# Loading x in two halves behind the fifth weight unit, and folding its squares by halves

**Profiler page.** How to read it: one execution, slowest core, us unless ns; L and a number is a source line. 1 busy time by engine, 2 the same in 40 slices (tenths; PEclk the granted TensorE clock), 3 DMA queues, 4 the chain that set the end, 5 groups by cost and what they waited for, 6 DMA issues and landing times.

```text
span 719.8 us, 12247 instructions; the slowest of 8 cores (711.6 to 719.8 us)
## 1 busy us (share of the span) xinstructions
PE 627.4 (87%) x4586; PEld 542.1 (75%) x4586; DVE 561.5 (78%) x1323; ACT 368.1 (51%) x757; POOL 90.5 (13%) x133
## 2 busy tenths in 40 slices
PE   7899999999999999999999999999999995523233
PEld 5799998978888856989899999999998763211011
DVE  2689998999999987777746999999877774684443
ACT  3664453577877737447446565655466741310001
POOL 2020030000000000000210000000000033434420
PEclk9899999999999999999999999999999999555555
DMA  8675589635354166974655778897788759999995
GB/s 237 196 207 181 183 218 282 173 111 169 111 137 137 59 209 206 261 217 146 203 174 178 215 225 261 254 273 229 209 252 270 213 161 320 327 343 335 336 341 180
DMA packets 39418, 157.28 MB, mean 219 GB/s; under 512 B 4928, under 2 KB 5408, under 8 KB 34880
## 3 DMA queue, kind: packets, MB, share of 16 engines
q1 hardware_dynamic: 26976, 96.22, 44.9%
q0 software_dynamic: 12384, 60.29, 26.0%
HBM read 155.28 MB, written 0.16 MB: 216 GB/s over the span
## 4 chain that ended last, share of the span: by engine, by line
PE 60%; DMA 16%; DVE 14%; ACT 5%; issue 2%; POOL 2%; SPq 1%; POOLq 0%; DVEq 0%; ACTq 0%
PE bank L461 11%; DMA arena<-in_euv,arena 9%; PE bank L454 7%; PE bank L455 6%; PE bank L456 6%; PE bank L463 5%; PE bank L882 5%; DMA ring_raw<-in_stream 4%; PE bank L495 4%; DVE ring_lo L1750 4%; DVE arena L1826 3%; PE bank L883 2%; ACT arena L1414 2%; DMA arena<-in_late 2%; DVE arena L2373 1%
## 5 line engine op out<-in xcount | busy, mean ns | idle before, releaser
L1750 DVE TENSOR_TENSOR ring_lo<-ring_raw,ring_hi 128x1024 fp32r<-128x1024 f32 x167 | 203.1, 1221 | 53.9 <-ACT ring_hi L1270 53.2
L1270 ACT ACTIVATE ring_hi<-ring_raw 128x1024 fp32r<-128x1024 f32 (+1 forms) x179 | 176.9, 996 | 77.6 <-DMA ring_raw<-in_stream 36.8
L454 PE MATMUL bank<-operand_parts,ring_hi 128*128 128x256 f32 (+1 forms) x536 | 157.0, 293 | 6.4 <-DVE ring_lo L1750 5.3
L455 PE MATMUL bank<-operand_parts,ring_hi 128*128 128x256 f32 (+1 forms) x536 | 152.2, 284 | 0.0
L456 PE MATMUL bank<-operand_parts,ring_lo 128*128 128x256 f32 (+1 forms) x536 | 152.0, 284 | 0.0
L461 PE MATMUL bank<-operand_parts,ring_hi 128*128 128x416 f32 x416 | 126.9, 370 | 0.2 <-DVE ring_lo L1750 0.2
L454 PEld LDWEIGHTS bank<-operand_parts,ring_hi 128*128 128x128 f32 x536 | 103.6, 193 | 15.5 <-DVE ring_lo L1750 9.8
L463 PE MATMUL bank<-operand_parts,ring_lo 128*128 128x208 f32 x416 | 107.1, 257 | 0.0
L455 PEld LDWEIGHTS bank<-operand_parts,ring_hi 128*128 128x128 f32 x536 | 103.7, 193 | 0.5 <-issue 0.2
L456 PEld LDWEIGHTS bank<-operand_parts,ring_lo 128*128 128x128 f32 x536 | 103.7, 193 | 0.0
L1826 DVE SCALAR_TENSOR_TENSOR arena<-arena 128x256 f32<-128x256 f32 x240 | 100.9, 478 | 1.5 <-ACT arena L1362 0.9
(11 more groups left out here) (394 smaller groups left out, 1054.0 us busy)
## 6 DMA issues: line engine op xcount, KB each, us to landing
ring_raw<-in_stream SPq DMA_DIRECT2D x178, 512.0 KB, 4.7
arena<-in_late POOLq DMA_DIRECT2D x32, 512.0 KB, 7.6
arena<-bias_rows POOLq DMA_DIRECT2D x8, 384.0 KB, 4.7
arena<-in_memT SPq DMA_DIRECT2D x4, 256.0 KB, 6.5
arena<-in_xT SPq DMA_DIRECT2D x1, 1024.0 KB, 14.0
arena<-in_xr POOLq DMA_DIRECT2D x1, 1024.0 KB, 14.0
arena<-in_w POOLq DMA_DIRECT2D x2, 512.0 KB, 17.9
arena<-in_memT POOLq DMA_DIRECT2D x1, 1024.0 KB, 5.7
```

Source lines behind the costliest of these rows:

```text
L454: pe.matmul(out, wh, xh, start=start, stop=False, **kw)
L455: pe.matmul(out, wh, xl, start=False, stop=False, **kw)
L1270: act.activation(w_hi[:, slot, 0:n], raw[:, slot, 0:n], ACT.Copy).then_inc(hi_ready, 1)
L1750: dve.tensor_tensor(w_lo[:, slot, 0:n], raw[:, slot, 0:n], (raw if n == 1 else w_hi)[:, slot, 0:n].bitcast(F32), ALU.subtract)\
```

**Starting point.**

| what | value |
|---|---|
| time, median of three runs | 721.85 us (721.19 to 722.03) |
| time of the profiled execution | 721.63 us |
| its span, slowest of 8 cores (core 0) | 719.8 us (cores 711.6 to 719.8) |
| TensorE busy | 627.4 us, 87% of the span |
| VectorE busy | 561.5 us, 78% |
| ScalarE busy | 368.1 us, 51% |
| mean granted TensorE clock, core 0 | 0.919 |
| x load: size, issue to landing | 1024.0 KB, 14.0 us |
| weight unit: size, median issue to landing | 512.0 KB, 4.7 us |

**Task.**

```python
D_MODEL = 1024; SEQ = 256; MEM_LEN = 256

def rms_norm(x, g):
    xf = x.astype(jnp.float32)
    y = xf * lax.rsqrt(jnp.mean(xf * xf, axis=-1, keepdims=True) + EPS)
    return (y * g.astype(jnp.float32)).astype(x.dtype)

def hybrid_mixer(h, w_in, ...):
    (u_conv, q, kc, vc, ks, vs, kw, vw, g_nsa_heads, g_conv, g_attn) = jnp.split(
        h @ w_in, SPLIT_POINTS, axis=-1)
    ...

def cross_attention(h, mem, wq, wkv, wo):
    k, v = jnp.split(mem @ wkv, 2, axis=-1)
    ...

def first_block(x, mem, norm_mix_g, w_in, ...):
    h = rms_norm(x, norm_mix_g[l])
    x = x + hybrid_mixer(h, w_in[l], ...)
    h = rms_norm(x, norm_x_g[l])
    x = x + cross_attention(h, mem, xq_w[l], xkv_w[l], xo_w[l])
    ...
```

**Change tried.** x is loaded by two transfers of four chunks each, issued right after unit 4 instead of one transfer issued ahead of unit 3. ScalarE squares each half when it lands, with the rounding of units 3 and 4 ahead of that. VectorE folds each half to one chunk by itself (two additions for each half, instead of three in all). TensorE adds the two folded chunks with two products into one bank, and does so after unit 4 instead of after unit 3. The indices of the semaphores that count squares follow.

```diff
--- before.py
+++ after.py
@@ -279,7 +279,8 @@
         bank_free = [sem(f"bank_free{b}") for b in range(8)]
         act_seq, dve_seq, pool_seq = sem("act_seq"), sem("dve_seq"), sem("pool_seq")
         consts_in = sem("consts_in")
-        x_in, mem2_in, mem_in = sem("x_in"), sem("mem_reloaded"), [sem(f"mem_quarter{k}") for k in range(4)]
+        x_in = [sem(f"x_half{k}") for k in range(2)]
+        mem2_in, mem_in = sem("mem_reloaded"), [sem(f"mem_quarter{k}") for k in range(4)]
         first_half_landed = sem("first_unit_first_half_landed")
         onehot_in = sem("onehot_in")
         w1_in = sem("w1_in")
@@ -565,8 +566,10 @@
 
             def norm_columns(k, b=3):
                 take(b, ("norm", k))
-                pe.wait_ge(squares_added, 1)
-                pe.matmul(bank[b][:, 0:S], ones[:], sq[:, 0, :], start=True, stop=True).then_inc(norm_sum, 1)
+                for half in range(2):
+                    pe.wait_ge(squares_added, half + 1)
+                    m = pe.matmul(bank[b][:, 0:S], ones[:], sq[:, half * HALF_C, :], start=half == 0, stop=half == 1)
+                m.then_inc(norm_sum, 1)
 
             def spread(k, b=3):
                 pe.wait_ge(row_diag, 1)
@@ -603,10 +606,9 @@
                 else:
                     project_cols(U["xk"] + n, 4 + cj % 4, ("xk", n), O_MEM if n == 2 else None, last=n == 5)
                 cj += 1
-                if n == 3:
+                if n == 4:
                     pe.wait_ge(init, 2)
                     norm_columns(N_MIX)
-                if n == 4:
                     pe.wait_ge(onehot_in, 32)
                     take(2, "brow")
                     pe.matmul(bank[2][0:NH, :], relb[0:32], onehot[0:32], start=True, stop=True).then_inc(brow_done, 1)
@@ -749,7 +751,7 @@
                 take(t, ("xv1", t))
             raw_row_unit(U["xv1"], 0, 0)
             take(5, "cvar")
-            pe.wait_ge(squares_added, 2)
+            pe.wait_ge(squares_added, 3)
             pe.matmul(bank[5][:, 0:S], ones[:], hf[:, 0, :], start=True, stop=True).then_inc(conv_var, 1)
             for j in range(1, 4):
                 raw_row_unit(U["xv1"], j, 0)
@@ -1125,13 +1127,15 @@
                     half = slice(k * D // 2, (k + 1) * D // 2)
                     sp.dma_start(raw[:, 0, half], stream[0][:, half]).then_inc((first_half_landed, landed[0])[k], 16)
             for u in range(1, RING):
-                if u == RING - 1:
-                    sp.dma_start(xT, xT_d).then_inc(x_in, 16)
                 load(u, u, False)
             for u in range(RING, UNITS):
                 if u - RING in RAW:
                     sp.wait_ge(unit_done, u - RING + 1)
                 load(u, u % RING, True)
+                if u == RING:
+                    for half in range(2):
+                        c = slice(half * HALF_C, (half + 1) * HALF_C)
+                        sp.dma_start(xT[:, c, :], xT_d[:, c, :]).then_inc(x_in[half], 16)
 
 
             for j in range(GROUPS):
@@ -1183,7 +1187,7 @@
                     pool.dma_start(z[kv][0:HD, odd:G:2, :], src[r, :, :]).then_inc(z_in[kv], 16)
                     pool.dma_start(z[kv][HD:P, odd:G:2, 0:S - 1], src[r, :, 1:S]).then_inc(z_in[kv], 16)
             bias_rows(1)
-            pool.wait_ge(norm_sq, 1)
+            pool.wait_ge(norm_sq, 2)
             pool.wait_ge(norm_out, KC)
             pool.dma_start(xr, xr_d).then_inc(rows_in, 16)
             for kv in range(2):
@@ -1342,9 +1346,14 @@
                 act.activation(a_hi[:, c, :], hf[:, c, :], ACT.Copy).then_inc(opnd_hi, 1)
             hi_to(2)
             hi_to(RING - 1)
-            act.wait_ge(x_in, 16)
-            act.activation(sq, xT, ACT.Square).then_inc(norm_sq, 1)
+            hi_to(RING)
             for j in range(6):
+                if j == 1:
+                    hi_to(RING + 1)
+                if j in (1, 2):
+                    c = slice((j - 1) * HALF_C, j * HALF_C)
+                    act.wait_ge(x_in[j - 1], 16)
+                    act.activation(sq[:, c, :], xT[:, c, :], ACT.Square).then_inc(norm_sq, 1)
                 if j == 5:
                     normed_operand(O_MIX, 0)
                 copy_cols("xk", j, kx[:, j, :])
@@ -1794,8 +1803,11 @@
                 after(dve.tensor_tensor(v[:, 0:2, :], v[:, 0:2, :], v[:, 2:4, :], ALU.add))
                 dve.tensor_tensor(v[:, 0, :], v[:, 0, :], v[:, 1, :], ALU.add).then_inc(squares_added, 1)
 
-            dve.wait_ge(norm_sq, 1)
-            squares_sum(sq)
+            for half in range(2):
+                dve.wait_ge(norm_sq, half + 1)
+                v = sq[:, half * HALF_C:(half + 1) * HALF_C, :]
+                after(dve.tensor_tensor(v[:, 0:2, :], v[:, 0:2, :], v[:, 2:4, :], ALU.add))
+                dve.tensor_tensor(v[:, 0, :], v[:, 0, :], v[:, 1, :], ALU.add).then_inc(squares_added, 1)
             dve.wait_ge(onehot_in, 32)
             dve.memset(brow[0:NH, 0:S], FAR).then_inc(brow_sb, 1)
             dve.wait_ge(consts_in, 48)
```

**Outcome.** Change in run time: +0.31%.

The changed kernel is slower. Over 16 runs of each, its median is 723.83 us against 721.88 us, and the ratio is 1.0031 with a 95% interval of 1.0018 to 1.0044, that is 1.3 to 3.2 us. (Executions in which one die ran at a lower clock than the other were left out of the ratio; on the three chips of the experiments nearly every execution was of this kind, so the times there, 760 to 768 us, are compared only with the kernel before on the same chip, and three single ones of 789 to 795 us are left out.)

A forecast was written before the change was run, and what follows sets the result against it. The prediction took the kernel, where the change acts, to be bound first by loads, then by TensorE. Its terms, -2.2 - 1 + 1.2 = -2.0 us, gave 719.8 us, range 717.0 to 722.3.

The forecast's parts named there:

- Unit 3 early, no wait, full clock: Unit 3 split before TensorE finishes unit 2 near 21.2 us; before, 2.99 us idle, then clock 0.50 from 24 us.
- The reciprocal of the norm 2.2 us earlier: After the norm's second product and root, the reciprocal starts near 28.7 us instead of 30.89: a term of -2.2 us.
- A smaller load brings units 0 and 1 forward by 1 us: At the start, less to load may bring units 0 and 1 forward: a term of -1 us.
- The 11.2 us from the reciprocal to the last operand chunk stay: VectorE and ScalarE work from 30.89 to 42.09 us, pacing units 6 and 7, keeps its length of 11.2 us.
- A new wait of some 3 us ahead of unit 6: TensorE idles there: unit 5 gives about 4 us of work against about 7 us for reciprocal, low parts and first chunks.
- 1 to 2 us lost to the half clock behind the new wait: On some cores the clock may fall after unit 6's wait, giving back 1 to 2 us; +1.2 in the sum.
- The product of the norm one unit later: The norm's product on TensorE follows unit 4, ending near 27.2 us, leaving only unit 5 between norm and unit 6.
- The gain should reach the end: The summed -2.0 us should carry to the kernel's end, as TensorE is over 90% busy for most of the span.
- The way to the other side: x's halves late, norm waits, half clock on units 6 and 7 of the slowest core: 723.5 us; slower had 0.12.

**Why the prediction was wrong.**

**The main cause of the outcome.** The changed kernel issues x behind unit 4, and unit 4 waits for a slot, until TensorE is done with unit 0. So x's issue moved from about 5 us (4.7 to 7.0) to 12.7 to 17.1 us, and 1024 KB of x now stand ahead of unit 5 in the queue. On the four cores of the profile where x was issued last (the late cores; the other four are the early ones), unit 5 was rounded 4.0 us later than before (28.52 against 24.56 us in the mean), though it was issued at the same time (19.40 against 19.44 us). The root of the norm, which stands in ScalarE's program 3.96 us behind that rounding, came late with it, and so did the reciprocal, by 3.9 us. The kernel's time is that of its slowest core. On the two further chips where the changed kernel ran beside the kernel before, the mean of its eight cores moved by only +0.4 and +0.2 us, and the time by +1.7 and +1.9 us: over a microsecond of the loss is spread between the cores, and not work of all of them. This part is shown by experiment. All four runs with x behind that wait had the slowest core further above the mean of its die than the kernel before (+0.9 to +1.4 us), and all five with x issued free of it had not (-0.3 to +0.1 us). That the root follows unit 5 is read from the traces (7 of the 8 cores of the changed kernel). And x's second half held unit 5 nearly as much as unit 5's own landing: its square ended only 0.3 to 1.3 us ahead of that rounding on the four late cores. A kernel with another order in ScalarE's program was not tried.

**Taking the wait away is not enough.** With x issued free of the wait, but still behind unit 3, the cores came level and the kernel stayed 1.3 to 2.5 us slower, because x then delayed unit 4, and ScalarE rounded unit 4 and did both squares ahead of unit 5. Only with x loaded and squared ahead of unit 3 and the product behind unit 3, as before, was the time that of the kernel before (+0.2 us, -0.6 to 1.1), with the split into halves kept. How much of this is the place of the loads and how much ScalarE's order, no run tells.

**Unit 3 early, no wait, full clock: right, but worth less than it seemed.** The prediction had unit 3 ready before TensorE asks for it. The wait of 2.99 us and the half clock behind it are gone on core 0, and all eight cores run at clock 1.00 from 21 to 30 us. But over the eight cores of the kernel before, that wait was 1.4 us in the mean, and two cores had none.

**The reciprocal of the norm 2.2 us earlier (28.7 instead of 30.89 us): the step that failed.** This is the largest term of the prediction's sum. It holds on core 0, where the reciprocal started at 28.00 us, and it was worked out from core 0 alone. There the half clock from 24 to 30 us made the norm late; the mean of the eight cores before was 29.24 us, and six others were at clock 1.00 in that window, one at 0.72. And it took TensorE's two units and the product for the path. On half the cores of the kernel before, and on seven of eight after, ScalarE's root stood 3.96 to 3.97 us behind the rounding of unit 5, so that the path ran through ScalarE's program and the landings that it waits for, and not through TensorE. The prediction never asked when x would be issued, and what would then stand ahead of unit 5: the SyncE program has the wait for unit 4's slot ahead of x. In the mean of the cores the reciprocal came 1.5 us later (30.77 us), and 3.9 us later on the four that set the time. The Trainium skill, TensorE: Matmul & The Clock Gate, section "Architectural detail: the array is 16× 32×32, not 1× 128×128", says that ScalarE and VectorE take their queued work in strict order; the traces agree, with the root 3.96 us behind the rounding of unit 5 whether the product stood behind unit 3 or unit 4.

**A smaller load brings units 0 and 1 forward by 1 us: too large.** Unit 2 started on TensorE at 16.75 us instead of 18.03 on core 0, but at 19.79 instead of 18.87 on core 4, and 0.4 us earlier in the mean of the eight cores (18.14 against 18.55 us).

**The 11.2 us from the reciprocal to the last operand chunk stay: right.** They are 11.19 us on core 0 (28.00 to 39.19) and 11.19 us on core 4 (33.29 to 44.48).

**A new wait of some 3 us ahead of unit 6, as long as the wait that goes: right on core 0 alone.** There the new wait was 3.14 us and the old one 2.99 us. Over the eight cores the new wait was 3.9 us in the mean (2.88 to 3.91 us on the four early cores, 4.45 to 4.64 us on the late ones), against 1.4 us of the old one.

**1 to 2 us lost to the half clock behind the new wait: too large for the mean.** The half clock came: the granted clock from 37 to 44 us was 0.52 on core 4 and 0.76 on cores 1, 3 and 7, against 1.00 on all eight cores before. What it cost is read at the rounding of unit 16, at about 60 us, as the shift of that rounding against the kernel before, less the shift of the reciprocal: 0.0 us on core 0, 1.2 us on core 4, 0.6 us in the mean.

**The product of the norm one unit later.** The part that its place has in the loss was priced by itself: with x loaded ahead of unit 3, moving only the product from behind unit 3 to behind unit 4 cost 3.0 us (2.1 to 3.9). With x loaded as the change does, it cost 0.4 us (-0.4 to 1.2), since there unit 5 is the later of the two.

**The gain should reach the end: the shift does, and on four cores it was a loss.** The late cores rounded unit 16 4.6 us later than before and the last weight unit 4.4 us later.

**The way to the other side was named** (x's halves late, the half clock on units 6 and 7 of the slowest core, 723.5 us), and slower had 12 chances in 100. It is what happened, at 723.83 us. But the late halves held up the root through ScalarE's order and unit 5's landing more than through the product, and it was four cores and not all; that the number fits to 0.3 us is in part luck.

**What stays open.** On the two further chips the mean core of the changed kernel moved by +0.4 and +0.2 us, while the mean reciprocal of one profiled execution on each was 30.3 and 30.5 us, about a microsecond later than the 29.24 us of the kernel before (which was profiled on the first chip only). Two kernels with the same mean (30.2 and 30.4 us) and x issued free of the wait lost 1.4 and 1.6 us in the mean core. On the first chip the traces show where the changed kernel makes it up, though not why: unit 16 is rounded 2.1 us later in the mean of the cores, unit 26, at about 90 us, still 2.1 us, the last unit 1.1 us later, and the mean span is the same; nearly all of this is gained by the four early cores.

**What to carry to other kernels.**

Before moving a load in an in-order issue queue, write down the wait that now stands ahead of it and every load that now stands behind it; here the wait for a slot held x, and x's 1024 KB held unit 5's landing, though unit 5 was issued on time. Read the path on all cores, not on the slowest: core 0 was the one on which the gain was largest, and a change that lets four cores gain 0.9 us and makes four lose 3.9 us is a loss. And where an engine's program is in order, a result that is wanted soon should not stand behind the handling of a transfer that may be late.

**What the runs showed of the hardware that had not been expected.**

The late cores are not scattered. In the three profiles of the changed kernel, on three chips, the four cores whose queue ran dry (the lowest DMA shares) were one of each of the pairs 0 and 1, 2 and 3, 4 and 5, 6 and 7: cores 1, 3, 4 and 7 in the first (x issued at 14.8 to 17.1 us, the partners 12.7 to 13.7), cores 1, 3, 5, 7 in the second (13.8 to 16.0, the partners 12.2 to 13.5), cores 1, 2, 5, 6 in the third (13.9 to 16.8, the partners 12.7 to 13.6). They had a DMA share of 0.31 to 0.70 from 14 to 18 us, their partners of 0.87 to 0.99. The same shows in the two profiles of the changed kernel with the norm's product put back behind unit 3: the four lowest shares (0.31 to 0.76) fell on one core of each pair.

It shows in the spans of all executions too. The two cores of a pair ended 4.8 to 5.1 us apart in the mean in the four runs with x behind the wait, 2.6 to 3.1 us in the kernel before on the same chips, and 2.7 to 3.4 us in the five runs with x issued free of it. (On the chip of the first profiles the spans of only one execution of the kernel before were kept, with 4.7 us, so nothing can be said there.)

The Trainium skill, HBM Reference, section "Specifications (TRN2)", says that the two cores of a domain share its bandwidth; these pairs agree with that, though no run shows which cores share a memory, nor one core of a pair loading alone.

The clock had a part in how late x was issued. On core 4 TensorE waited 3.95 us for the last two quarters of the memory, until 13.01 us; its granted clock, 1.00 up to then, was 0.50 from 14 to 16 us, while it finished unit 0, whose slot x waited for. Core 3 waited 2.24 us, stayed at 1.00, and issued x at 14.77 us against 17.09 us. The kernel before shows the same fall: after waits of 3.94 and 2.98 us for the memory, cores 1 and 7 had 0.59 and 0.50 from 14 to 18 us. There x was already on its way.
